# Expert layer of two token streams: rows gathered from a table in DRAM and outputs summed in DRAM, in place of one-hot matmuls

## What was changed

Layer 0 alone is changed; layer 1, with one stream, keeps the one-hot form. The search also keeps the indices of the top 8 (`max_index`); they are turned once by TensorE and made into row numbers, one per partition. The normalised tokens are stored to a table in DRAM. GpSimd issues four indirect DMAs per expert: two gathers of 128 rows (2 KB each for x, 1 KB for c), issued ahead of use, and two that add 128 rows of output into sums in DRAM, each of them after the one before it on its stream. The sums are set to zero at the start of the kernel. ScalarE applies the gate value as it copies the down product out of PSUM. After the last expert the sums are loaded back, turned by TensorE and added to XC by VectorE. The matmuls with one-hot matrices, their building, and the adds to XC after every second expert are gone from layer 0.

```diff
--- before.py
+++ after.py
@@ -198,6 +198,20 @@
         b.add((i, "aT"), len(sets))
         for k in range(HT_FIRST, 2 * na):
             b.at[((i, "ht"), k)] = b.next_step()
+        if i == 0:
+            b.add((i, "idx"))
+            for s in sets:
+                b.add((i, "first", "XT", s))
+            b.loop(); r.loop()
+            for e in range(2):
+                r.add((i, e, "w"), 12)
+                for m, s in (("G", "x"), ("G", "c"), ("U", "x"), ("U", "c"), ("T", "x"), ("XT", "x"), ("T", "c"),
+                             ("Y", "x"), ("Y", "c"), ("XT", "c")):
+                    b.add((i, e, m, s))
+            b.end(NE // 2); r.end(NE // 2)
+            for s in sets:
+                b.add((i, "lastS", s), DC)
+            continue
@@ -297,7 +311,9 @@
...
-    k["iota"] = np.broadcast_to(np.arange(CAPX, dtype=np.float32), (P, CAPX)).copy()
+    part = np.stack([np.arange(P) // SET[s]["n"] for s in ("x", "c")], 1).astype(np.float32)
+    k["iota"] = np.concatenate([np.broadcast_to(np.arange(CAPX, dtype=np.float32), (P, CAPX)), part], 1)
+    k["zeros"] = np.zeros((T // 2, D), np.float32)
@@ -336,6 +352,9 @@
...
+        h_rows = {s: nc.dram_tensor(f"h_rows_{s}", (o["tok"] * o["parts"], o["w"]), F32).ap() for s, o in SET.items()}
+        sums = {s: nc.dram_tensor(f"expert_sums_{s}", (o["tok"] * o["parts"], o["w"]), F32).ap() for s, o in SET.items()}
+        by_token = lambda rows, s: rows.rearrange("(k p q) w -> p k (q w)", p=P, q=SET[s]["parts"])
@@ -624,6 +657,11 @@
...
+            for s in ("x", "c"):
+                o = SET[s]
+                flat = sums[s].rearrange("(h t q) w -> h t (q w)", h=2, q=o["parts"])
+                for h in range(2):
+                    pool.dma_start(flat[h], I["zeros"][0:o["tok"] // 2, :]).then_inc(S[f"scattered_{s}"], 16)
@@ -646,6 +684,47 @@
...
+
+            for k in range(AC):
+                s = "x" if k < TC else "c"
+                for j in range(2):
+                    pool.wait_ge(*me.read((0, "ht"), 2 * k + j))
+                pool.dma_start(by_token(h_rows[s], s)[:, k - SET[s]["t0"], :], HTOK[:, k, :])\
+                    .then_inc(S["rows_stored"], 16)
+            pool.wait_ge(*me.next("idx_ready"))
+            pool.wait_ge(S["rows_stored"], 16 * AC)
+
+            def gather(e):
+
+                for j, s in enumerate(SETS[0]):
+                    if e == 2:
+                        pool.wait_ge(*me.full((0, "first", "XT", s)))
+                    if e > 2:
+                        me.it = (e - 3) // 2
+                        pool.wait_ge(*me.full((0, (e - 3) % 2, "XT", s)))
+                        me.it = None
+                    col = min(e, NE - 1)
+                    pool.indirect_dma_start(F["XG" + s][e % 2], None, h_rows[s],
+                                            bass.IndirectOffsetOnAxis(ap=IDX[:, j, col:col + 1], axis=0))\
+                        .then_inc(S[f"gathered_{s}{e % 2}"], 16)
+
+            def scatter(e):
+
+                for j, s in enumerate(SETS[0]):
+                    me.it = e // 2
+                    pool.wait_ge(*me.read((0, e % 2, "Y", s)))
+                    me.it = None
+                    pool.wait_ge(S[f"scattered_{s}"], 32 + 16 * e)
+                    pool.indirect_dma_start(sums[s], bass.IndirectOffsetOnAxis(ap=IDX[:, j, e:e + 1], axis=0),
+                                            F["Y" + s][e % 2], None, compute_op=ALU.add)\
+                        .then_inc(S[f"scattered_{s}"], 16)
+
+            gather(0)
+            gather(1)
+            for e in range(NE):
+                if e + 2 <= NE:
+                    gather(e + 2)
+                scatter(e)
@@ -829,6 +908,43 @@
...
+                if i == 0:
+                    act.wait_ge(*me.next("idx_ready"))
+
+                    def across(e, what, s, dst):
+                        act.wait_ge(*me.full((i, e, what, s)))
+                        b = me.bank((i, e, what, s))
+                        act.activation(dst, b[:, 0:SET[s]["w"]], ACT.Copy).then_inc(me.freed((i, e, what, s)), 1)
+
+                    for s in sets:
+                        across("first", "XT", s, F["XS" + s][0])
+                    with act.Fori(0, NE // 2) as it:
+                        me.begin(it, {})
+                        for e in range(2):
+                            for s in sets:
+                                act.wait_ge(*me.full((i, e, "G", s)))
+                                b = me.bank((i, e, "G", s))
+                                act.activation(F["SG" + s][0], b[:, 0:SET[s]["w"]], ACT.Silu).then_inc(
+                                    me.freed((i, e, "G", s)), 1)
+                            across(e, "T", "x", F["ATx"][0])
+                            across(e, "XT", "x", F["XSx"][1 - e])
+                            across(e, "T", "c", F["ATc"][0])
+                            for j, s in enumerate(sets):
+                                act.wait_ge(S[f"scattered_{s}"], it * 32 + 16 * (e + 1))
+                                act.wait_ge(*me.full((i, e, "Y", s)))
+                                b = me.bank((i, e, "Y", s))
+                                act.activation(F["Y" + s][e], b[:, 0:SET[s]["w"]], ACT.Copy,
+                                               scale=GATE[:, j, bass.ds(it * 2 + e, 1)]).then_inc(
+                                    me.freed((i, e, "Y", s)), 1)
+                            across(e, "XT", "c", F["XSc"][1 - e])
+                        me.end(NE // 2)
+                    act.wait_ge(S["scattered_x"], 32 + 16 * NE)
+                    for k in range(TC):
+                        act.dma_start(HTOK[:, k, :], by_token(sums["x"], "x")[:, k, :]).then_inc(
+                            S[f"sums_loaded{k}"], 16)
+                    act.wait_ge(S["scattered_c"], 32 + 16 * NE)
+                    act.dma_start(HTOK[:, TC:AC, :], by_token(sums["c"], "c")).then_inc(S["sums_loaded_c"], 16)
+                    continue
@@ -1256,10 +1372,11 @@
                        ((i, "n2c"), C, DC, D, xc, lambda c: ac2[:, i, 1, 1, c:c + 1], hc, ivc, "scaled")][:len(sets)])
 
                 dve.wait_ge(*me.own_signs("scaled"))
-                v.memset(PA[:, :, :], -1.0).then_inc(me.stepped(), 1)
-                for s in sets:
-                    v.memset(E["Y" + s], 0.0).then_inc(me.stepped(), 1)
-                    v.memset(E["PT" + s], 0.0).then_inc(me.stepped(), 1)
+                if i:
+                    v.memset(PA[:, :, :], -1.0).then_inc(me.stepped(), 1)
+                    for s in sets:
+                        v.memset(E["Y" + s], 0.0).then_inc(me.stepped(), 1)
+                        v.memset(E["PT" + s], 0.0).then_inc(me.stepped(), 1)
@@ -1276,6 +1393,55 @@
...
+                if i == 0:
+                    v.tensor_tensor(LG[:, 0:na, :], LG[:, 0:na, :], bc(2), ALU.mult).then_inc(S["aff_ready"], 1)
+                    for j, s in enumerate(sets):
+                        o = SET[s]
+                        a0, n, cap = o["at"], o["tok"], o["n"]
+                        aff = AT[:, a0:a0 + n]
+                        dve.wait_ge(*me.full((i, "aT"), j))
+                        b = me.bank((i, "aT"), j)
+                        v.tensor_copy(aff, b[0:NE, 0:n]).then_inc(me.freed((i, "aT"), j), 1)
+                        dve.wait_ge(*me.read((i, "aT"), j))
+                        for r in range(cap // 8):
+                            c0 = j * CAPX + 8 * r
+                            top = TOPV[:, c0:c0 + 8]
+                            v.max(top, aff).then_inc(me.stepped(), 1)
+                            dve.wait_ge(*me.steps())
+                            v.max_index(TOPI[:, c0:c0 + 8], top, aff).then_inc(me.stepped(), 1)
+                            dve.wait_ge(*me.steps())
+                            if r < cap // 8 - 1:
+                                v.match_replace(aff, top, aff, -1.0).then_inc(me.stepped(), 1)
+                                dve.wait_ge(*me.steps())
+                        for k, src in ((0, TOPI), (2, TOPV)):
+                            last = v.tensor_copy(TOPR[:, k + j, :].rearrange("p (q c) -> p q c", c=cap),
+                                                 src[:, j * CAPX:j * CAPX + cap].unsqueeze(1)
+                                                 .to_broadcast([NE, o["parts"], cap]))
+                        last.then_inc(S["a_ready"], 1)
+                    dve.wait_ge(*me.full((i, "idx")))
+                    b = me.bank((i, "idx"))
+                    for j, s in enumerate(sets):
+                        v.tensor_scalar(IDX[:, j, :], b[:, j * NE:(j + 1) * NE], float(SET[s]["parts"]),
+                                        iota[:, CAPX + j:CAPX + j + 1], ALU.mult, ALU.add).then_inc(me.stepped(), 1)
+                    v.tensor_copy(GATE, b[:, 2 * NE:4 * NE].rearrange("p (a e) -> p a e", a=2)).then_inc(
+                        me.freed((i, "idx")), 1)
+                    dve.wait_ge(*me.read((i, "idx")))
```

(113 more changed lines are left out.)

## The program it belongs to

```python
def expert_choice_ffn(h, w_router, w_gate, w_up, w_down):
    B, n, D = h.shape                                   # D = 1024
    cap = EC_CAPACITY_FACTOR * n // N_EXPERTS           # 2 * n // 16
    logits = jnp.einsum('bnd,de->bne', h, w_router).astype(jnp.float32)
    aff = jax.nn.softmax(logits, axis=-1)
    g, idx = lax.top_k(aff.transpose(0, 2, 1), cap)
    xs = jax.vmap(lambda hb, ib: hb[ib])(h, idx)
    a = jnp.einsum('becd,edf->becf', xs, w_gate)        # w_*: (16, 1024, 1024)
    u = jnp.einsum('becd,edf->becf', xs, w_up)
    y = jnp.einsum('becf,efd->becd', jax.nn.silu(a) * u, w_down)
    y = y * g[..., None].astype(y.dtype)
    return jax.vmap(lambda yb, ib: jnp.zeros((n, D), yb.dtype).at[ib.reshape(-1)].add(yb.reshape(-1, D)))(y, idx)

# second_block, for i in range(2):
x_new = x_new + g2 * expert_choice_ffn(modulate(x_new, norm2_g[i], sh2, sc2), w_router[i], w_gate[i], w_up[i], w_down[i])
if not last:                                            # layer 0 only
    ctx = ctx + cg2 * expert_choice_ffn(modulate(ctx, norm2_g[i], csh2, csc2), w_router[i], w_gate[i], w_up[i], w_down[i])
```

## The kernel as it stood

| | before |
|---|---|
| median of 3 executions | 3123.56 us (3123.31 to 3126.13) |
| profiled execution: its own time, and its span | 3123.71 us, 3121.9 us |
| busy: PE, PEld, DVE, ACT, POOL | 94%, 43%, 36%, 16%, 1% |
| chain that ended last | PE 85%, DMA 6%, DVE 5%, ACT 2% |
| queue q1 (the weights) | 193776 packets, 574.52 MB, 48.4% of 16 engines' span |
| queue q0 (GpSimd's) | 1920 packets, 6.06 MB, 0.6% of 16 engines' span |

### One profiled run, no edit

How to read it: one execution, slowest core, us unless ns; L and a number is a source line. 1 busy time by engine, 2 the same in 40 slices (tenths; PEclk the granted TensorE clock), 3 DMA queues, 4 the chain that set the end, 5 groups by cost and what they waited for, 6 DMA issues and landing times.

```text
span 3121.9 us, 31322 instructions
## 1 busy us (share of the span) xinstructions
PE 2923.2 (94%) x12678; PEld 1334.4 (43%) x12678; DVE 1136.9 (36%) x2090; ACT 491.8 (16%) x1034; POOL 17.3 (1%) x33
## 2 busy tenths in 40 slices
PE   7999899999999989989699999999999988999998
PEld 3543444434444445655344444444445533333333
DVE  6435520177741042761522222222246432222122
ACT  2121220010000031150311111111131420111011
POOL 1000000000000000000000000000000000000000
PEclk9899999999999999999899999999999999999999
DMA  7414202345664210101077677876721016999998
GB/s 283 150 41 142 72 25 81 109 154 218 233 240 157 74 41 34 68 14 41 14 270 279 272 274 304 321 271 269 273 76 54 27 54 275 387 392 370 393 390 319
DMA packets 196374, 582.25 MB, mean 187 GB/s; under 512 B 10784, under 2 KB 76960, under 8 KB 187088
## 3 DMA queue, kind: packets, MB, share of 16 engines
q1 hardware_dynamic: 193776, 574.52, 48.4%
q0 software_dynamic: 1920, 6.06, 0.6%
q10 hardware_dynamic: 608, 0.71, 0.1%
HBM read 579.14 MB, written 2.12 MB: 186 GB/s over the span
## 4 chain that ended last, share of the span: by engine, by line
PE 85%; DMA 6%; DVE 5%; ACT 2%; issue 1%; DVEq 0%; SPq 0%
PE ps L1389 82%; DMA ring<-in_w_up 6%; PE ps L1835 1%; ACT W L685 1%; DVE stat L1031 1%; DVE inv L916 1%; PE ps L1395 1%; DVE W L1293 0%; DVE W L1291 0%; DVE W L1342 0%; ACT W L698 0%; DVE W L1195 0%; DMA ring<-in_w_in 0%; PE ps L1497 0%; DVE stat L1029 0%
## 5 line engine op out<-in xcount | busy, mean ns | idle before, releaser
L1389 PE MATMUL ps<-ring,W 128*64 128x512 f32 (+2 forms) x6240 | 896.5, 489 | 36.9 <-DMA ring<-in_w_up 21.5
L1389 PE MATMUL ps<-HT,ring 128*128 128x512 f32 (+1 forms) x2128 | 860.1, 566 | 24.7 <-ACT HT L673 21.1
L1389 PEld LDWEIGHTS ps<-HT,ring 128*128 128x128 f32 x2128 | 406.3, 191 | 474.4 <-issue 461.7
L1389 PEld LDWEIGHTS ps<-ring,W 128*64 128x64 f32 (+2 forms) x6240 | 329.6, 124 | 577.4 <-issue 452.6
L1389 PE MATMUL ps<-W 128*64 128x512 f32 (+9 forms) x1784 | 495.2, 524 | 34.1 <-ACT W L698 20.3
L1389 PEld LDWEIGHTS ps<-W 128*64 128x64 f32 (+4 forms) x1784 | 211.7, 161 | 282.8 <-issue 262.9
L1389 PE MATMUL ps<-W,ring 128*128 128x512 f32 (+2 forms) x736 | 322.2, 597 | 10.2 <-DMA ring<-in_w_in 5.3
L1150 DVE SCALAR_TENSOR_TENSOR XC<-ps,mod,XC 128x512 f32<-128x512 f32 (+1 forms) x256 | 164.9, 665 | 358.1 <-PE ps L1389 344.2
L872 DVE CUSTOM_DVE_ANT_0 prods<-ring,cond,pcol 128x1024 f32<-128x1024 f32 x208 | 266.9, 1283 | 28.9 <-DMA ring<-in_ada_w 13.3
L1389 PEld LDWEIGHTS ps<-W,ring 128*128 128x128 f32 (+2 forms) x736 | 136.1, 186 | 193.4 <-issue 190.3
L1361 DVE TENSOR_TENSOR W<-ps,W 128x512 f32<-128x512 f32 (+1 forms) x48 | 28.9, 603 | 463.4 <-PE ps L1389 463.4
(11 more groups left out here) (173 smaller groups left out, 1377.5 us busy)
## 6 DMA issues: line engine op xcount, KB each, us to landing
ring<-in_w_gate SPq DMA_DIRECT2D x139, 1024.0 KB, 7.7
ring<-in_w_up SPq DMA_DIRECT2D x139, 1024.0 KB, 8.3
ring<-in_w_down SPq DMA_DIRECT2D x139, 1024.0 KB, 9.1
ring<-in_ada_w SPq DMA_DIRECT2D x48, 1024.0 KB, 8.1
ring<-in_w_in SPq DMA_DIRECT2D x30, 1024.0 KB, 7.4
ring<-in_w_ada_rest SPq DMA_DIRECT2D x16, 1024.0 KB, 6.4
ring<-in_w_ada_first SPq DMA_DIRECT2D x8, 1024.0 KB, 10.9
ring<-in_w_out SPq DMA_DIRECT2D x8, 1024.0 KB, 4.9
```

Of the source, the lines that this page charges most:

```text
L1389: ins = nc.tensor.matmul(o, l, r, start=start, stop=stop)
```

## Measured

Faster: a run takes 3.7% less time than it did.

The changed kernel took 3006.05 us (median of 4, 3001.87 to 3014.54) beside 3123.45 us for the kernel before on the same chip: a ratio of 0.9626, 95% interval 0.9604 to 0.9647, or about 117 us less. The profiled execution took 3014.54 us (span 3012.7 us), the longest of the four.

The account below looks back on a forecast made before the run. TensorE bounds layer 0's expert loop, with the weights' DMA nearly meeting it after the change. 3123.6 us less 122 (16 x 7.6) plus 24 outside the loop gives about 3025 us, range 2985 to 3070.

Parts of the forecast that it names:

- The old period: Layer 0's expert loop before the change: TensorE is the limit, 99.38 of 100 us busy, one expert taking 44.3 us.
- What TensorE keeps: Layer 0's expert loop: one-hot matmuls (9.0 us per expert) and turns (under 1 us) go, leaving about 34.5 us of matmuls.
- The weights come close: Layer 0's expert loop: 12.6 MB of weights take 32.4 us per expert, indirect traffic 3 us; 36.7 us per expert taken.
- A sum is also read when it is added to: Indirect transfers in the expert loop: gathers and adding stores bring 0.8 MB per expert, counted as 1.2 MB for the read.
- The ring's slots come free only in c's share of each product: Weight ring in the expert loop: late slots keep TensorE's and the weights' limits from overlapping perfectly; 36.7 us per expert taken.
- GpSimd's four transfers as the strongest rival: Expert loop: in-order indirect DMAs over 11 us each set a period beyond 44 us; chance of slower by over 0.2%, 0.07.
- Added time around the loop: Outside the expert loop: about 6 us before it, 12 us after it, 6 us for the zero fill at the start.
- The sum: Whole kernel: 3123.6 us less 122 saved in the loop plus 24 added outside, about 3025 us.

## Afterwards

### Why the prediction was right, and which of its terms were off

The prediction was 3025 us in a range of 2985 to 3070; the kernel went from 3123.5 to 3006.1 us. **The main cause: in the expert loop with two streams TensorE alone set the pace, and the one-hot gathers and spreads, with their turns, were 10.6 us of its 44.3 us per expert. Without them, and with no indirect transfer in the loop, TensorE needs 33.67 us (busy 199.36 of 200 us); the gathers and adding stores, which share the DMA engines with the weights, lift the period to 36.4 us.** Two runs close this from both sides: with 9.4 us of redone matmuls put into the changed kernel's experts the period was 43.0 us and the time 3112.4 us beside 3121.6 us before; with most one-hot matmuls left out of the kernel before, and nothing put in their place, the period fell from 44.3 to 37.2 us and the time from 3118.3 to 3002.2 us.

- **The old period, TensorE's 44.3 us** (read from 99.38 of 100 us busy and a DMA share of 0.76). Right. VectorE's work, 50 us in 200 before and 5.6 us after, most of it one-hot building and adds, cost nothing: with all of it kept and 7.15 us of matmuls per expert cut, the period fell by 7.1 us.
- **What TensorE keeps, forecast 34.5 us.** It is 33.67 us. The groups of matmuls were read as 9.0 us per expert and the turns as under 1 us; 10.6 us went. The reading spread 38.9 us over the 191 us of its window, but these are the matmuls of four experts, 177 us. Over exactly fourteen experts of the kernel before (1573.17 to 2193.30 us) the rows are:

```profile
L1389 PE MATMUL ps<-W 128*64 128x512 f32 x224 | 51.2, 598 | 0.0
L1389 PE MATMUL ps<-W 128*128 128x512 f32 x112 | 49.2, 592 | 0.0
...
L1389 PE MATMUL ps<-W 64*128 64x256 f32 x112 | 20.8, 389 | 0.0
L1389 PE MATMUL ps<-W 128*32 128x256 f32 x224 | 15.0, 385 | 0.0
L1395 PE MATMUL ps<-ident,W 128*128 128x128 f32 x84 | 12.2, 282 | 0.0
```

The four groups are 136.2 us, 9.7 per expert, and the turns (the last row) 0.9, together 10.6.

- **The weights come close, floor 35.4 us with the indirect traffic; period forecast 36.7 us.** The period is 36.46 us over fourteen experts, at a DMA share of 0.98, and TensorE waits for weights. The floor is right: with all indirect transfers of the loop gone the DMA engines were busy for 0.96 of 33.67 us, 32.3 us per expert, and GpSimd's queue took a further 49 us of them in the changed kernel, 3.1 us per expert, where 3 us were counted. That these 3.1 us lift the period by only 2.75 us is due to TensorE: its 33.67 us leave the engines 1.4 us of slack. The parts of the rise depend on the order. The gathers, put in first, went into the slack and cost 0.02 us (33.67 to 33.69 us); plain stores on top cost 1.79 us (to 35.48), and making them add 0.94 us (to 36.42). In the engines' own time the three are nearly alike: 1.0, 1.0 and 1.2 us per expert.
- **A sum is also read when it is added to.** The profile's byte counts do not show such a read (25.33 MB on GpSimd's queue with and without the adding), but the queue's packets rise from 7136 to 9696, and its time on the DMA engines by 19 us over 32 stores, which had taken 15 us without the adding. On this the Trainium skill, in "Collectives: The Full Stack", "The bandwidth ceiling: the fold count and why AG ≠ RS ≠ AR", says of a collective's reduce step that the add in the DMA path isn't slow in itself but needs two source reads and so two read descriptors per chunk. The trace agrees in that the stores' time on the engines about doubles (15 to 34 us); the packets rise by more, from 64 to 144 per store.
- **The ring's slots come free only in c's share of each product, so the two limits won't overlap perfectly** (1.3 us, a size chosen and not worked out). The trace of the changed kernel bears the mechanism out. Between the DMA engines' 35.4 us and the period of 36.42 lie some 1.0 us. In the expert whose up product of x starts at 1723.13 us, SyncE issued no tile from 1727.1 to 1736.2 us, 8.6 us of it waiting for TensorE to give back a slot, and from 1736 to 1737 us the engines had a busy share of 0.05; in the next experts the same stretch of 4.5 us, from 11.9 us behind the up product on, has a share of 0.63 to 0.73. The hole is there without indirect transfers too, but then TensorE was busy all the time with the same six slots. So by these traces the ring costs time only where the engines have next to none to spare. No run had more slots, so how much of the 1.0 us they would give back was not measured, and that the forecast's 1.3 us came close is luck in its size.
- **GpSimd's four transfers as the strongest rival** (slower if each took over 11 us). Not near: a gather takes GpSimd 1.0 us to issue and an adding store 1.6 us, 5.2 us of each expert's 36.5.
- **Added time around the loop, forecast 24 us; this is the step that missed by most.** It measured 12.7 us. At the period over fourteen experts, sixteen save 125.4 us (122 forecast). Of the profiled difference of 109.2 us that leaves 16.2 us added elsewhere, 3.5 of it in layer 1, which is unchanged code. The zero fill and everything up to the router added 1.5 us, not 6, and three runs with the fill (1490.2 to 1491.2 us up to the norm ahead of the router) against one without (1490.9), all at a granted clock of 0.99 in the first 300 us, show nothing for it. In the profiled executions before and after, the fill raised the DMA share between 20 and 60 us from 0.65 to 0.87, so there was room for it. From that norm to the first up product it was 1.7 us, not 6: the index searches (0.67 us each in x, 0.41 in c) replace the ranks, the table is stored during the search, and TensorE turns the first gathered rows 3.5 us after GpSimd issued them, in place of a one-hot build and gather. The tail added 9.5 us, not 12: the last adding store takes 8.7 us, the reload 11.5 us, and adds and turns 9 us, against the old gather for an expert that doesn't exist, one-hot turns and the last spread.
- **The sum.** The median gained 117.4 us and the forecast was 98. The surplus of 19 us is 11.3 us less added around the loop (12.7 measured for 24), 3.4 us more saved in it, less the 3.5 us in layer 1, and 8.2 us by which the medians lie further apart than the profiled executions (109.2 us). The last is most likely the clock and not the change. The profiled execution of the changed kernel, 3014.5 us, had a mean granted clock of 0.972, and its other three, 3001.9 to 3006.5 us, had 0.977. In the seven traces a granted clock of 0.95 instead of 0.99 in the first 300 us goes with 7 to 10 us more up to the norm ahead of the router. The profiled execution of the kernel before had the 0.95, and its four timed ones, 3123.3 to 3126.1 us, were no shorter; later executions of it took 3121.6 to 3127.9 us at a mean granted clock of 0.977 to 0.979 and 3114.5 to 3119.6 us at 0.981 or 0.982. So about 109 us of the 117 are the change's, and against these the forecast of 98 was closer.

### What to carry to other kernels

Moving a gather or scatter by one-hot matmul to indirect DMA pays by TensorE's time only down to the point where the DMA engines are full: work out the weights' time per step first, as the saving ended 2.75 us above TensorE's own time here. Count the indirect transfers in the engines' time (here 1.0 us per expert for the gathers, 2.1 for the adding stores), and take off the slack that TensorE leaves; what a transfer costs when it is added alone (0.02 us for the gathers) holds only while there is slack. A store-reload-turn chain of 31 us at the end comes on top. Look for holes in the stream once the engines are nearly full: slots that come free late cost TensorE nothing while the engines had slack, and up to some 1 us per expert without it. Count a window's rows by whole periods: 191 us of a loop whose gathers and spreads come in bursts read 9.0 us per expert where 9.7 stand. Work that only fills an engine off the limit, such as VectorE's one-hot building here, is worth nothing in the sum.

### What the runs showed of the hardware that was not expected

- Gathers and plain stores of the same rows (0.39 MB per expert, 2 KB and 1 KB each) took the same time on the DMA engines, 1.0 us, though the period rose by 0.02 us for the one and by 1.79 us for the other. The gathers had taken the share of busy engines to 0.99. With the plain stores it was 0.97 of a longer period, so the engines' idle time rose from 0.3 to 1.1 us per expert, and that is the rest of the 1.79 us. Why it rose, and what a store would cost alone, was not measured.
- The add raises the packets of a store from 64 to 144 on average (7136 to 9696 for 32 stores, and 5088 without any), its time on the DMA engines from 1.0 to 2.1 us for an expert's two, and its landing time for x from 6.4 to 9.3 us, with no byte more in the profile.
- With one core at work the DMA engines reached 410 to 420 GB/s in slices of 5 us, above the 388 GB/s that layer 1's weights averaged: most slices there are at 407 to 417 GB/s too, with dips to 210 to 330 in between. The Trainium skill, in "DMA: Bandwidth & Descriptors", "Where 436 GB/s comes from", puts the ceiling of the fabric at 435 GB/s; the slices here stay under it.
- Layer 1's weight-bound loop, the same code in all seven profiled executions, took from 490.2 to 495.0 us for its 15 intervals.
